# Reordering the mixer span of a hybrid decoder block: forget projection first, its scan and exponentials under the value projection, and narrower key loads in the score products

## The diff under test

In each span the forget projection (hf) comes first and mm second. ScalarE makes the logarithm, and VectorE the scan over it, while the mm projections and the value projection (hi) run; the exponentials follow there too, in between the weight splits; `exp(bh)` is written to `sgh` instead of `tmp1`. GpSimd makes the decay arguments of chunk 0 between its weight splits, and no longer clears `region`. On VectorE the row arithmetic, then the convolution, then the decayed keys of chunk 0 stand ahead of the products that need hq. TensorE makes the query, key and value products after hq, then the row transposes, and only then the hg and mo projections. The score products load only the `n_s = (i + 1) * 16` keys that a block of queries can see, where they loaded all 128; what is not written in PSUM is masked, and PSUM is set to zero once at the start.

```diff
--- before.py
+++ after.py
@@ -132,5 +132,5 @@
     for j in range(H):
-        b.add(("mm", j), "D")
-    for j in range(H):
         b.add(("hf", j), "A")
+    for j in range(H):
+        b.add(("mm", j), "D")
     for i in range(NCH):
@@ -140,4 +140,2 @@
     for j in range(H):
-        b.add(("hg", j), "D")
-    for j in range(H):
         b.add(("qkm", j), "A")
@@ -146,6 +144,8 @@
         b.add(("vm", i), "D")
-    for j in range(H):
-        b.add(("mo", j), "A")
     b.add("cols", "D")
     b.add("wp", "D")
+    for j in range(H):
+        b.add(("hg", j), "D")
+    for j in range(H):
+        b.add(("mo", j), "A")
     for c in range(NCH):
@@ -189,3 +189,3 @@
     out = []
-    for name, c0 in (("mm", C_MM), ("hf", C_HF), ("hi", C_HI), ("hq", C_HQ), ("hg", C_HG), ("mo", C_MO)):
+    for name, c0 in (("hf", C_HF), ("mm", C_MM), ("hi", C_HI), ("hq", C_HQ), ("hg", C_HG), ("mo", C_MO)):
         for u in range(4):
@@ -421,23 +421,27 @@
                 first_gates = at["g0", 0]
-                for n in range(first_gates):
-                    lo(n)
+                def key_decay(c, i):
+                    if c and i < NSUB - 1:
+                        pool.wait_ge(ev("keys_read"), (c - 1) * (NSUB - 1) + i + 1)
+                    elif c:
+                        pool.wait_ge(ev("ps_ready"), J.ready(("sc", c - 1)))
+                    n_s = (i + 1) * SUB
+                    ref = bh[:, :, c * CH + i * SUB + SUB // 2 - 1:c * CH + i * SUB + SUB // 2]
+                    g.tensor_tensor(kdec[:, :, i, 0:n_s], ref.broadcast_to([P, H, n_s]),
+                                    bh[:, :, c * CH:c * CH + n_s], ALU.subtract).then_inc(ev("kexp_arg"), 1)
+                for n in range(at["hi", 1] + 1):
+                    lo(n)
                 pool.wait_ge(ev("bh_ready"), 1)
                 pool.wait_ge(ev("stored_before"), 1)
-                g.memset(region[:], 0.0).then_inc(ev("kdec_zero"), 1)
-                pool.wait_ge(ev("kdec_zero"), 1)
-                for c in range(NCH):
+                for i in range(NSUB):
+                    key_decay(0, i)
+                    if i in (2, 4, 6):
+                        lo(at["hi", 1] + i // 2)
+                for n in range(at["hi", 1] + 4, first_gates + 4):
+                    lo(n)
+                for c in range(1, NCH):
                     for i in range(NSUB):
-                        if c and i < NSUB - 1:
-                            pool.wait_ge(ev("keys_read"), (c - 1) * (NSUB - 1) + i + 1)
-                        elif c:
-                            pool.wait_ge(ev("ps_ready"), J.ready(("sc", c - 1)))
-                        n_s = (i + 1) * SUB
-                        ref = bh[:, :, c * CH + i * SUB + SUB // 2 - 1:c * CH + i * SUB + SUB // 2]
-                        g.tensor_tensor(kdec[:, :, i, 0:n_s], ref.broadcast_to([P, H, n_s]),
-                                        bh[:, :, c * CH:c * CH + n_s], ALU.subtract).then_inc(ev("kexp_arg"), 1)
-                    if c == 0:
-                        for n in range(first_gates, first_gates + 4):
-                            lo(n)
+                        key_decay(c, i)
@@ -477,2 +481,4 @@
+            v.memset(ps[:, :, :], 0.0).then_inc(ev("ps_blank"), 1)
+            dve.wait_ge(ev("ps_blank"), 1)
             dve.wait_ge(ev("const"), 1)
@@ -514,3 +520,5 @@
                 link(v.tensor_copy(mmT[:, :, 0:3], mmT[:, :, SPAN:SPAN + 3]))
-                for j in range(H):
+                def stream_in(j):
                     ready(("mm", j))
@@ -518,9 +526,11 @@
                     freed(("mm", j))
-                for j in range(H):
-                    link(v.tensor_scalar(conv[:, j], mmT[:, j, 0:SPAN], cw[:, 0, j:j + 1], cb[:, j:j + 1],
-                                         ALU.mult, ALU.add))
-                    for w in range(1, 4):
-                        link(v.scalar_tensor_tensor(conv[:, j], mmT[:, j, w:w + SPAN], cw[:, w, j:j + 1],
-                                                    conv[:, j], ALU.mult, ALU.add))
-                    dve.sem_inc(ev("conv_lin"), 1)
+                def decayed_keys(c):
+                    for i in range(NSUB):
+                        n_s = (i + 1) * SUB
+                        dve.wait_ge(ev("kexp"), c * NSUB + i + 1)
+                        link(v.scalar_tensor_tensor(kdec[:, :, i, 0:n_s], kdec[:, :, i, 0:n_s], BIG,
+                                                    kh[:, :, c * CH:c * CH + n_s], ALU.min, ALU.mult))
+                    dve.sem_inc(ev("kdec"), 1)
@@ -531,13 +541,3 @@
                 link(v.tensor_scalar(kh[:], tmp1, -1.0, 1.0, ALU.mult, ALU.add))
-                for j in range(H):
-                    dve.wait_ge(ev("conv_sig"), j + 1)
-                    link(v.tensor_tensor(conv[:, j], conv[:, j], smo[:, j], ALU.mult), "conv_ready")
-                for j in range(H):
-                    dve.wait_ge(ev("hq_sig"), j + 1)
-                    link(v.tensor_tensor(qin[:, j], bank(("hq", j), P, SPAN), qin[:, j], ALU.mult))
-                    freed(("hq", j))
-                for j in range(H):
-                    dve.wait_ge(ev("hg_sig"), j + 1)
-                    link(v.tensor_tensor(sgh[:, j], bank(("hg", j), P, SPAN), sgh[:, j], ALU.mult))
-                    freed(("hg", j))
+                stream_in(0)
@@ -549,7 +549,2 @@
                 link(last, "bh_ready")
-                b4 = bh[:].rearrange("p h (n s) -> p (h n) s", s=SUB)
-                t4 = tmp1.rearrange("p h (n s) -> p (h n) s", s=SUB)
-                mid = b4[:, :, SUB // 2 - 1:SUB // 2].broadcast_to([P, H * NCH * NSUB, SUB])
-                link(v.tensor_tensor(t4, b4, mid, ALU.subtract), "qexp_arg")
                 b3 = bh[:].rearrange("p h (n s) -> p (h n) s", s=CH)
@@ -558,12 +553,11 @@
                 link(v.tensor_tensor(k3, lastb, b3, ALU.subtract), "kout_arg")
-                dve.wait_ge(ev("qexp"), 1)
-                link(v.scalar_tensor_tensor(qdec[:], tmp1, BIG, qin[:], ALU.min, ALU.mult), "qdec")
-                dve.wait_ge(ev("qin_exp"), 1)
-                link(v.tensor_tensor(qin[:], qin[:], tmp1, ALU.mult), "qin")
+                stream_in(1)
+                b4 = bh[:].rearrange("p h (n s) -> p (h n) s", s=SUB)
+                t4 = tmp1.rearrange("p h (n s) -> p (h n) s", s=SUB)
+                mid = b4[:, :, SUB // 2 - 1:SUB // 2].broadcast_to([P, H * NCH * NSUB, SUB])
+                link(v.tensor_tensor(t4, b4, mid, ALU.subtract), "qexp_arg")
+                stream_in(2)
+                stream_in(3)
                 dve.wait_ge(ev("kout_exp"), 1)
                 link(v.tensor_tensor(kout, kout, kh[:], ALU.mult), "kout")
-                for i in range(NCH):
-                    ready(("vm", i))
-                    link(v.tensor_copy(va[:, i, :, 0:P], bank(("vm", i)).rearrange("p (h v) -> p h v", h=H)), "vm")
-                    freed(("vm", i))
@@ -582,11 +576,10 @@
                 link(v.memset(padneg[:], 0.0))
-                def decayed_keys(c):
-                    for i in range(NSUB):
-                        n_s = (i + 1) * SUB
-                        dve.wait_ge(ev("kexp"), c * NSUB + i + 1)
-                        link(v.scalar_tensor_tensor(kdec[:, :, i, 0:n_s], kdec[:, :, i, 0:n_s], BIG,
-                                                    kh[:, :, c * CH:c * CH + n_s], ALU.min, ALU.mult))
-                    dve.sem_inc(ev("kdec"), 1)
+                for j in range(H):
+                    link(v.tensor_scalar(conv[:, j], mmT[:, j, 0:SPAN], cw[:, 0, j:j + 1], cb[:, j:j + 1],
+                                         ALU.mult, ALU.add))
+                    for w in range(1, 4):
+                        link(v.scalar_tensor_tensor(conv[:, j], mmT[:, j, w:w + SPAN], cw[:, w, j:j + 1],
+                                                    conv[:, j], ALU.mult, ALU.add))
+                    dve.sem_inc(ev("conv_lin"), 1)
                 decayed_keys(0)
@@ -597,2 +590,18 @@
                 dve.sem_inc(ev("dwp"), 1)
+                for j in range(H):
+                    dve.wait_ge(ev("conv_sig"), j + 1)
+                    link(v.tensor_tensor(conv[:, j], conv[:, j], smo[:, j], ALU.mult), "conv_ready")
+                for j in range(H):
+                    dve.wait_ge(ev("hq_sig"), j + 1)
+                    link(v.tensor_tensor(qin[:, j], bank(("hq", j), P, SPAN), qin[:, j], ALU.mult))
+                    freed(("hq", j))
+                dve.wait_ge(ev("qexp"), 1)
+                link(v.scalar_tensor_tensor(qdec[:], tmp1, BIG, qin[:], ALU.min, ALU.mult), "qdec")
+                dve.wait_ge(ev("qin_exp"), 1)
+                link(v.tensor_tensor(qin[:], qin[:], sgh[:], ALU.mult), "qin")
+                for i in range(NCH):
+                    ready(("vm", i))
+                    link(v.tensor_copy(va[:, i, :, 0:P], bank(("vm", i)).rearrange("p (h v) -> p h v", h=H)), "vm")
+                    freed(("vm", i))
                 ready("cols")
@@ -603,5 +612,8 @@
```

(112 more changed lines are left out.)

## What the kernel has to compute

```python
xn = rmsnorm(h, norm_mix[l])
hq, hf, hi, hg, mm, mo, mif, gates = jnp.split(xn @ w_in[l], IN_SPLITS, axis=-1)
f = lb + (1.0 - lb) * jax.nn.sigmoid(hf)              # forget gate
q_h, k_h, logf_h, v_h = silu(hq), 1.0 - f, jnp.log(f), hi
y_hg = head_rmsnorm(hgrn2_chunkwise(q_h, k_h, v_h, logf_h), hg_norm[l]) * silu(hg)
c = silu(causal_depthwise_conv(mm, ml_conv_w[l], ml_conv_b[l]))
q_m, k_m, v_m = c @ ml_wq, c @ ml_wk, mm @ ml_wv      # per head
y_ml = (head_rmsnorm(mlstm_chunkwise(q_m, k_m, v_m, log_i, log_fm), ml_norm[l]) + ml_skip[l] * c) * sigmoid(mo)
h = h + (g0 * (y_hg @ w_branch_hg[l]) + g1 * (y_ml @ w_branch_ml[l])) @ w_out[l]

# hgrn2_chunkwise, per chunk: b_ is the cumulative sum of logf in the chunk
decay  = exp(b_[t] - b_[s]) for s <= t, else 0        # per channel d
scores = einsum('td,sd,tsd->ts', q_, k_, decay)
o      = scores @ v_ + (q_ * exp(b_)) @ state
state  = exp(b_last)[:, None] * state + (k_ * exp(b_last - b_)).T @ v_
```

## Baseline

| | before |
|---|---|
| median of three runs | 3030.16 us |
| profiled execution, its own time | 3028.89 us |
| span of its profile | 3027.3 us |
| granted TensorE clock, mean | 0.925 |
| TensorE matmul busy | 2740.7 us (91%) |
| TensorE weight load busy | 2450.1 us (81%) |
| VectorE busy | 1782.4 us (59%) |
| ScalarE busy | 1460.6 us (48%) |
| GpSimd busy | 911.6 us (30%) |

### Its profile

One profiled execution on the slowest core, in us unless ns is written; L12 is line 12 of the kernel. 1 busy time (PEld: TensorE's weight loads), 2 busy tenths in 40 slices (PEclk: granted clock), 3 DMA queues, 4 the chain that ended last, 5 costly groups with the idle time before them and its releaser, 6 DMA issues. The chain is left out here.

```text
span 3027.3 us, 47143 instructions
## 1 busy us (share of the span) xinstructions
PE 2740.7 (91%) x16268; PEld 2450.1 (81%) x16269; DVE 1782.4 (59%) x2201; ACT 1460.6 (48%) x1722; POOL 911.6 (30%) x760
## 2 busy tenths in 40 slices
PE   5989979799797999359999999999999999999994
PEld 5889969789687998239888988888888888888883
DVE  3473124650155511657776877777677767777776
ACT  3543133533135331135665565566556656655665
POOL 4532415415055152331312222132223113221311
PEclk9978979779898699569999999999999999999997
DMA  4312434114342033377876887787678768877877
GB/s 108 98 28 70 146 100 128 32 30 145 118 113 70 8 108 107 141 273 270 290 260 230 297 286 243 262 293 274 226 278 288 259 235 303 284 232 276 295 260 262
DMA packets 387716, 584.63 MB, mean 193 GB/s; under 512 B 28640, under 2 KB 164320, under 8 KB 387552
## 3 DMA queue, kind: packets, MB, share of 16 engines
q1 hardware_dynamic: 367584, 536.07, 52.5%
q0 software_dynamic: 20032, 47.25, 6.1%
HBM read 548.19 MB, written 48.55 MB: 197 GB/s over the span
## 5 line engine op out<-in xcount | busy, mean ns | idle before, releaser
L1889 DVE TENSOR_TENSOR wlo<-raw,whi 128x2048 fp32r<-128x2048 f32 x389 | 883.0, 2287 | 311.4 <-ACT whi L1824 311.4
L1824 ACT CAST whi<-raw 128x2048 fp32r<-128x2048 f32 x389 | 779.8, 2024 | 112.7 <-PE eps L1736 47.0
L418 POOL TENSOR_TENSOR ring_parts<-ring,ring_parts 128x1024 fp32r<-128x1024 f32 x144 | 347.7, 2424 | 597.3 <-ACTq L755 597.3
L1644 POOL DMA_INDIRECT sum_rows<-yA,toA x33 | 63.9, 1936 | 1021.1 <-ACT yB L1870 695.7
L979 PE MATMUL ps<-xrow_parts,ring_parts 128*128 128x384 f32 x1728 | 318.8, 337 | 0.0
L979 PEld LDWEIGHTS ps<-xrow_parts,ring_parts 128*128 128x128 f32 x1728 | 302.0, 189 | 1.0 <-issue 0.5
L782 ACT CAST ring_parts<-ring 128x1024 fp32r<-128x1024 f32 x144 | 151.1, 1049 | 258.9 <-DMA ring<-w_in 250.7
L1761 PE MATMUL eps<-xhi,whi 128*128 128x224 f32 x1920 | 235.0, 275 | 4.9 <-issue 4.9
L1761 PE MATMUL eps<-xhi,wlo 128*128 128x224 f32 x1920 | 234.0, 274 | 0.0
L1761 PE MATMUL eps<-xlo,whi 128*128 128x224 f32 x1920 | 234.0, 274 | 0.0
L1761 PEld LDWEIGHTS eps<-xhi,whi 128*128 128x128 f32 x1920 | 224.0, 192 | 10.9 <-issue 10.9
(11 more groups left out here) (382 smaller groups left out, 4319.2 us busy)
## 6 DMA issues: line engine op xcount, KB each, us to landing
raw<-exp_w_gu SPq DMA_DIRECT2D x261, 1024.0 KB, 7.3
raw<-exp_w_down SPq DMA_DIRECT2D x128, 1024.0 KB, 7.8
ring<-w_in SPq DMA_DIRECT2D x120, 512.0 KB, 3.9
ring<-w_out SPq DMA_DIRECT2D x12, 1024.0 KB, 7.6
xrow<-rows SPq DMA_DIRECT2D x7, 1536.0 KB, 6.9
ring<-w_branch_hg SPq DMA_DIRECT2D x12, 512.0 KB, 3.4
ring<-w_branch_ml SPq DMA_DIRECT2D x12, 512.0 KB, 3.4
h_rows<-region SPq DMA_DIRECT2D x3, 1536.0 KB, 10.8
```

The source lines that it names most:

```text
L418: g.tensor_tensor(lo_part(n), raw_part(n), hi_part(n).bitcast(F32), ALU.subtract)\
L1644: g.indirect_dma_start(out=d["sum"], out_offset=bass.IndirectOffsetOnAxis(ap=to[b][0:NB[b]], axis=0), in_=y_[b][0:NB[b]], in_offset=None, ...
L1824: a.copy(placed(whi, n), taken(n)).then_inc(ev("hi_made"), 1)
L1889: v.tensor_tensor(placed(wlo, n), taken(n), placed(whi, n).bitcast(F32), ALU.subtract) .then_inc(ev("lo_made"), 1)
```

## Expected

TensorE was taken to bound the kernel, busy nearly all the time except for waits before the chunk loop. 16.9 + 6 + 4 - 5 = about 22 us a span, 66 us in all, gave 2964 us; range 2930 to 3000 us.

## On the chip

The kernel now needs 0.96% less time.

| | before | after |
|---|---|---|
| median | 3031.42 us (3028.89 to 3033.17, 4 runs) | 3002.59 us (2998.09 to 3004.15, 4 runs) |
| ratio | | 0.9904, 95% interval 0.9891 to 0.9916 |
| profiled execution, its own time | 3028.89 us | 3001.48 us |
| span of its profile | 3027.3 us | 2999.6 us |
| granted TensorE clock, mean | 0.925 | 0.931 |

A forecast was written before the change was run, and what follows sets the result against it.

The forecast's parts named there:

- The removed waits: TensorE between projections and chunk loop: three waits for ScalarE and VectorE, 50.6 us together, 16.9 us a span, would go.
- one new wait of about 5 us a span: TensorE reaches query and key products four units earlier, while the convolution starts later, behind scan and rows: about 5 us lost.
- its case for the other side: ScalarE and VectorE, in order, delay weight splits and convolution by over 27 us a span: about 3045 us; slower, chance 0.04.
- One wait: The first of TensorE's three waits ahead of the chunk loop: for banks that ScalarE frees only after the exponentials.
- The clock: Chunk 0 starts at full clock behind dense projections, falling only within the scores, instead of starting at 0.50: 6 us a span.
- The scores: Score products load 72 columns on average: about 27%, 10 us a span, at most; 4 counted, VectorE nearly full in chunk 1.
- The blanking of PSUM: Setting PSUM to zero at the start lies under the initial loads and costs nothing.

## Looking back

### Why the prediction was wrong

The direction was right, the size was not: 66 us were forecast, 28.8 us measured, and the forecast range of 2930 to 3000 us missed the 3002.6 us. The main cause of the measured gain is the narrower key loads. With them alone the kernel took 3000.3 us, as little as with the whole change; with the new order alone it took 3022.5 us (0.3% under before, interval 0.15% to 0.45%). On top of the narrow loads this order is worth nothing that these runs show. So 66 us were missed because the new order, which was to bring most of them, brought next to nothing; the larger gain of the loads hid a part of that.

**The removed waits: forecast 16.9 us a span, net about zero.** The prediction read three waits of TensorE ahead of the chunk loop and said that they would go. They went. It allowed for one new wait of about 5 us a span, for the convolution. Two kinds came: 7.1 us a span for the convolution's product and 7.5 us a span for GpSimd's low weight parts (22.5 us over three spans), which the prediction named only in its case for the other side. 16.9 us of waits became 14.6 us. Behind the new ones TensorE runs at the lower clock, as it did behind the old: the query and key products took 4.43 us behind their wait and 2.74 where they had none, and TensorE's busy time in the stretch rose from 111.7 to 114.0 us. So the stretch from the first projection to the chunk loop is 128.70 us before and 128.68 us after in the second span. This is the step that failed: 16.9 us less 5 of new waits were counted as gain, and none of it came. The waits are not a property of the late position of the gate rows; they are what is left when three helper engines, each in program order, get their work in a new sequence. One wait was also put down to the wrong work, which did not matter once it was gone: the bank that TensorE waited 7.2 us for was freed behind the row exponential, the logarithm and three table loads of ScalarE (532.31 to 540.49 us), and the large exponentials came only after that.

**Where the waits for the splits came from.** GpSimd and ScalarE wait for each other in turn. In the second span ScalarE had to wait for GpSimd's last decay argument before its last key exponential, the high part of the next weight chunk came only behind that and the row exponentials, and GpSimd, which had idled 4.35 us, made the low part then:

```profile
492.95 0.63 ACT L839 ACTIVATE region<-region 128x512 f32<-128x512 f32 x1 [4.00 <-POOL region L431]
496.10 1.04 ACT L794 CAST ring_parts<-ring 128x1024 fp32r<-128x1024 f32 x1
```

**Where the wait for the convolution came from.** The prediction put it on scan and rows standing ahead of the convolution. The larger part was something else: the eight decayed keys of chunk 0 stood ahead of the convolution's product and took 10.15 us, and were needed only some 50 us later. With this one step moved behind it, the wait was gone and the kernel took 2970.4 us, 32 us less than the change as made and 30 us less than the narrow loads alone. So the reordering could pay; the order chosen on VectorE withheld it. That 2970.4 us lies close to the forecast 2964 us is partly luck, as the loads gave more and the clock less than was counted. Whether moving the early keys would also pay in the old order, where they took 3.91 us ahead of another product that TensorE waited 6.3 us for, was not tried.

**The work on VectorE was not of fixed length.** Three taps of the convolution took 1.93 us with GpSimd idle and 6.08 us beside two of GpSimd's splits. VectorE and then GpSimd after the change, in the second span:

```profile
494.00 1.93 DVE L582 SCALAR_TENSOR_TENSOR conv<-mmT,cw,conv 128x384 f32<-128x384 f32 x3
496.08 0.48 DVE L579 TENSOR_SCALAR conv<-mmT,cw,cb 128x384 f32<-128x384 f32 x1 [0.15 <-DVE conv L582]
496.59 6.08 DVE L582 SCALAR_TENSOR_TENSOR conv<-mmT,cw,conv 128x384 f32<-128x384 f32 x3
```

```profile
497.26 5.00 POOL L418 TENSOR_TENSOR ring_parts<-ring,ring_parts 128x1024 fp32r<-128x1024 f32 x2 [4.35 <-ACTq L767]
```

Three taps that should take 1.93 us end at 502.67, just behind the end of the two splits at 502.26 us. By the Trainium skill (SBUF — State Buffer, "Who interferes with whom") a VectorE instruction with two SBUF inputs contends with a GpSimd instruction that reads SBUF, and the one that comes second is held until the first is done; the ends in this trace agree with it. So the mean of 1126 ns for a later tap, which the prediction took from the kernel before, was 0.64 us of work and the rest waiting for GpSimd. Such a mean moves when the order does: it was 1185 ns after the change, near enough, and 879 ns with two splits placed earlier. The eight decayed keys moved more, from 3.91 us before to 10.15 us beside four splits. These 6.2 us are most of the 7.1 us that TensorE waited. With two splits placed earlier the kernel took 2986.2 us; the waits for the splits had grown (27.1 against 22.5 us), but the decayed keys took 5.93 us instead of 10.15, the convolution's product 8.58 instead of 2.67, and the wait for that product fell from 21.4 to 4.2 us over three spans, in part because TensorE came later.

**The clock: forecast 6 us a span.** Chunk 0 did start at full clock. In the second span its transposes and its products with the row maxima took 1.6 us where they had taken 3.0. With the new order alone its scores took 12.13 us where they had taken 13.84. But over the three spans the chunk loops of that kernel's profile are only 2.8 us shorter, 0.9 us a span: the granted clock was 1.00 as the scores of chunk 0 began, 0.59 in the next window of 4 us and 0.50 behind it. That profiled execution took 3.8 us more than the median of its kernel; by the medians, 3022.5 and 3032.7 us, the whole new order gave 10.2 us, 3.4 us a span, so the clock was over-rated by either count. And with narrow loads the head start of chunk 0 ended in a wait for VectorE.

**The scores: forecast 4 us a span, measured 9.7 us.** With the narrow loads alone the three chunk loops were 29.0 us shorter. The score products fell from 36.9 to 21.2 us in the second span of the whole change, 15.7 us. The prediction scaled by the time of a load of 64 columns against one of 128 (136 and 191 ns), took 27% as the most there could be (those two times give 25% for 72 columns), and then less than half of it. Here each product streams only 16 columns, so the load sets the pace, and the time followed the number of keys loaded: in a chunk at the lower clock throughout, 13.84 us became 8.09, a factor of 0.58, with 0.56 of the columns. The Trainium skill (TensorE: Matmul & The Clock Gate, "LDWEIGHTS (loading the stationary operand)") has the load time grow in proportion to the columns; the score products agree with it, 0.58 against 0.56. The record of the 64-column load was a poor scale, for it came from products that stream 129 columns, where the load does not set the pace: eight products with 64 columns loaded followed each other in 1.03 us and eight with 128 in 1.09 us.

**What was given back.** Of the 15.7 us a span some 6 came back as waits. TensorE is done with the scores earlier, but VectorE takes the masked copy of them only after the next chunk's keys: in the second span TensorE waits 5.8 and 2.1 us for it, where it waited 1.7 us before. With the masked copy moved ahead of the keys the kernel took 2979.6 us, 23 us less than the change as made, and these waits were gone, though 6.0 us of another came. The prediction saw that VectorE is nearly full in chunk 1, and cut its estimate for that; the larger wait came in chunk 0.

**The blanking of PSUM** costs nothing, as predicted: the first projection of the first span starts at 44.64 us before and 44.61 us after.

**What stays open.** Moving the splits and moving the keys do not add up: both together took 2980.8 us, the keys alone 2970.4 us. The trace shows that the next split became late behind the key and row exponentials; which order of the splits would serve best was not tried, nor were the keys and the masked copy moved in one kernel.

**The account of a span.** Forecast were 11.9 us from waits, 6 from the clock and 4 from the scores, 21.9 us in all. The profiles show the stretch ahead of the chunk loop 0.5 us longer and the chunk loop 9.8 us shorter, 9.3 us in all.

### What to carry to other kernels

When work moves under another stage, add up for every helper engine, in its program order, when each product that the main engine will wait for is ready in the new order; a wait that disappears says only that its own cause is gone. Put work for the next stage behind the product that is waited for now: one such step, 10 us of early keys, cost here the whole gain of a large reordering. Where a matmul streams few columns, count its time by the columns of its load.

### What the runs showed of the hardware

- A score product of 16 streamed columns runs at the pace of its weight load: 64 instructions took 13.84 us with 128 columns loaded (before) and 8.09 us with 72 on average (narrow loads alone), both at the lower clock, granted 0.50.
- VectorE operations that read two tensors from SBUF are held up by GpSimd's splits: three taps took 1.93, 2.59, 4.57 or 6.08 us, and the eight decayed keys 3.91, 5.93 or 10.15 us, by what GpSimd did beside them.
- TensorE's clock fell within score products that kept it busy without a gap. Before the change, in the second chunk of the second span, it was granted 1.00 as they began (602.19 us) and 0.50 before they ended (612.31 us), and TensorE's last wait had ended 9.2 us before they began. Windows of 4 us of the kernel before (us, then busy us of PE, PEld, DVE, ACT, POOL, then clock, DMA share, GB/s):

```profile
600.00:604.00 4.00, 4.00 (x35) 3.54 (x33) 2.85 (x10) 0.43 (x2) 0.30 (x1) 1.00 0.02 4
604.00:608.00 4.00, 4.00 (x31) 4.00 (x30) 3.13 (x8) 2.96 (x13) 2.48 (x4) 0.79 0.00 0
608.00:612.00 4.00, 4.00 (x21) 4.00 (x20) 3.71 (x6) 2.56 (x8) 2.44 (x3) 0.50 0.00 0
```
